# Regrouping the small scan products of an SSD block into three visits per head group

### What is the reference?

```python
proj = h @ w_in[l]                        # 512 x 1024 by 1024 x 10272
u, v, z, xbc, dt_raw, gate_a, gate_b = jnp.split(proj, offs, axis=-1)
y_b = ssd_branch(z, xbc, dt_raw, ...)     # conv of 4 taps, silu, scan, gate, norm

def step(state, inp):                     # scan over the 4 chunks
    x_c, a_c, B_c, C_c = inp
    cum = jnp.cumsum(a_c, axis=1)
    decay = jnp.exp(jnp.where(causal, seg, -jnp.inf))
    cb = jnp.einsum('bign,bjgn->bgij', C_c, B_c)
    y_intra = jnp.einsum('bgij,bghij,bjghp->bighp', cb, decay, x_c)
    y_inter = jnp.einsum('bign,bghpn->bighp', C_c, state) * jnp.exp(cum)[..., None]
    w_end = jnp.exp(last[:, None] - cum)
    new_state = state * jnp.exp(last)[..., None, None] + jnp.einsum(
        'bjgn,bjgh,bjghp->bghpn', B_c, w_end, x_c)
    return new_state, y_intra + y_inter
```

### What was edited?

A group's scan has visits at steps 2, 18 and 34. The first turns chunks 0 and 1 (banks 4 and 3), and takes the outputs of the previous group's chunks 2 and 3. The second has the state products of chunks 0 and 1, into two halves of bank 5, and turns chunks 2 and 3. The third has the state product of chunk 2 and the outputs of chunks 0 and 1. The last group runs 56 steps, with its last outputs at step 50. The steps of ScalarE and VectorE and the places of the row loads are renumbered; the scaled inputs `xw` of chunk 3, which nothing reads, are no longer made.

```diff
--- before.py
+++ after.py
@@ -321,7 +321,7 @@
             for jj in range(2):
                 turn(("z", 2 * g + jj), s_F, 6 * g + 5 + jj)
     ring[("v", 0, 0)] = (BK[6], s_dta, 8)
-    ring[("v", 1, 0)] = (BK[3], s_pc, 7)
+    ring[("v", 1, 0)] = (BK[3], s_xn, 32)
     for c, b in ((1, 1), (2, 2), (3, 0)):
         ring[("v", 0, c)] = (BK[b], *freed_by[b])
     for c, b, turn_no in ((1, 0, 3), (2, 1, 1), (3, 2, 2)):
@@ -524,7 +524,8 @@
         rows_after = {}
         for n in range(30):
             g, c = divmod(n, NC)
-            rows_after[(tile0[("cv", 4 * g + 4)] if g < 7 else tile0[("v", 0)]) + 5 + (10 * c + 10) // 8] = n + 2
+            t = (tile0[("cv", 4 * g + 4)] if g < 7 else tile0[("v", 0)]) + 5 + (1, 2, 5, 5)[c]
+            rows_after.setdefault(t, []).append(n + 2)
         mod_after = {tile0[name] + 2: q for q, name in enumerate(MODS)}
         for t in range(6, NT):
             load(t)
@@ -532,8 +533,8 @@
                 rows_out()
                 load_rows(0)
                 load_rows(1)
-            if t in rows_after:
-                load_rows(rows_after[t])
+            for n in rows_after.get(t, ()):
+                load_rows(n)
             if t in y_after:
                 if y_after[t] == 1:
                     y_rows_out()
@@ -958,30 +959,36 @@
             def turned(c):
                 n, sl = 4 * g + c, slice(c * 128, (c + 1) * 128)
                 pe.wait_ge(s_F, 6 * g + 4)
-                pe.wait_ge(s_xn, n) if n > 0 else pe.wait_ge(s_pc, 5)
+                pe.wait_ge(s_xn, n - 1) if n > 1 else pe.wait_ge(s_pc, 5)
+                bank = BK[4 - c % 2]
                 for j in range(3):
-                    pe.transpose(BK[4][:, j * 128:(j + 1) * 128], F[j][:, sl], ident[:, :])
-                pe.matmul(BK[4][:, 384:512], F[2][:, sl], F[3][:, sl], start=True, stop=True).then_inc(s_tr, 1)
+                    pe.transpose(bank[:, j * 128:(j + 1) * 128], F[j][:, sl], ident[:, :])
+                pe.matmul(bank[:, 384:512], F[2][:, sl], F[3][:, sl], start=True, stop=True).then_inc(s_tr, 1)
 
             def state_new(c):
                 n = 4 * g + c
                 pe.wait_ge(s_xn, n + 1)
-                pe.wait_ge(s_xw, n + 1)
+                pe.wait_ge(s_xw, 3 * g + c + 1)
                 if n > 0:
-                    pe.wait_ge(s_st, 3 * g + c)
-                pe.matmul(BK[5][:, 0:256], xn[n % 2][:, 256:384], xw[n % 2][:, :], start=True, stop=True).then_inc(s_sn, 1)
-
-            for s in range(48):
-                for c in range(NC):
-                    if s == 10 * c + 2:
-                        turned(c)
-                        if c > 0:
-                            state_new(c - 1)
-                        if c == 0 and g > 0:
-                            outputs(g - 1, 1)
-                        if c == 2:
-                            outputs(g, 0)
-                if (g, s) == (7, 42):
+                    pe.wait_ge(s_st, 3 * g + (0, 0, 2)[c])
+                pe.matmul(BK[5][:, c % 2 * 256:c % 2 * 256 + 256], xn[n % 2][:, 256:384], xw[n % 2][:, :], start=True,
+                          stop=True).then_inc(s_sn, 1)
+
+            for s in range(56 if g == 7 else 48):
+                if s == 2:
+                    turned(0)
+                    turned(1)
+                    if g > 0:
+                        outputs(g - 1, 1)
+                if s == 18:
+                    state_new(0)
+                    state_new(1)
+                    turned(2)
+                    turned(3)
+                if s == 34:
+                    state_new(2)
+                    outputs(g, 0)
+                if (g, s) == (7, 50):
                     outputs(7, 1)
                 yield
 
@@ -1599,14 +1606,15 @@
                 act.wait_ge(s_tr, n + 1)
                 if n >= 2:
                     act.wait_ge(s_M, n - 1)
-                act.activation(xn[n % 2][:, :], BK[4][:, :], ACTF.Copy).then_inc(s_xn, 1)
-
-            for s in range(48):
+                act.activation(xn[n % 2][:, :], BK[4 - c % 2][:, :], ACTF.Copy).then_inc(s_xn, 1)
+
+            for s in range(56 if g == 7 else 48):
                 for c in range(NC):
-                    if s == 10 * c + 3:
+                    if s == (3, 4, 19, 20)[c]:
+                        natural(c)
+                    if s == (5, 9, 36, 40)[c]:
                         decays(c, 0)
-                        natural(c)
-                    if s == 10 * c + 4:
+                    if s == (6, 10, 37, 41)[c]:
                         decays(c, 1)
                 yield
 
@@ -2316,6 +2324,7 @@
 
             def inputs_end(c):
                 n = 4 * g + c
+                v.wait_ge(s_xn, n + 1)
                 v.wait_ge(s_dtv, 8)
                 v.tensor_tensor(h4(xw[n % 2][:, :]), h4(xn[n % 2][:, 0:256]), colh(WE, c), ALU.mult).then_inc(s_xw, 1)
 
@@ -2337,40 +2346,40 @@
                                 ALU.mult).then_inc(s_ch, 1)
 
             def state_next(c):
-                n, to = 4 * g + c, state[c % 2]
-                v.wait_ge(s_sn, 3 * g + c + 1)
+                n, to, new = 4 * g + c, state[c % 2], BK[5][:, c % 2 * 256:c % 2 * 256 + 256]
+                v.wait_ge(s_sn, 3 * g + (2, 2, 3)[c])
                 if n > 1:
                     v.wait_ge(s_yi, 4 * g + (0, 0, 2)[c])
                 if c == 0:
-                    v.tensor_copy(to[:, :], BK[5][:, 0:256]).then_inc(s_st, 1)
+                    v.tensor_copy(to[:, :], new).then_inc(s_st, 1)
                 else:
                     v.wait_ge(s_st, 3 * g + c)
                     own(v.tensor_tensor(h4(to[:, :]), h4(state[(c - 1) % 2][:, :]), colh(EL, c), ALU.mult))
                     v.wait_ge(s_dve, nown)
-                    v.tensor_tensor(to[:, :], to[:, :], BK[5][:, 0:256], ALU.add).then_inc(s_st, 1)
-
-            for s in range(48):
+                    v.tensor_tensor(to[:, :], to[:, :], new, ALU.add).then_inc(s_st, 1)
+
+            for s in range(56 if g == 7 else 48):
                 for c in range(NC):
-                    if s == 10 * c + 4:
+                    if s == (4, 6, 35, 38)[c]:
                         inputs(c)
-                    if s == 10 * c + 5:
+                    if s == (5, 7, 22, None)[c]:
                         inputs_end(c)
-                    if s == 10 * c + 6:
+                    if s == (8, 12, 39, 43)[c]:
                         decayed(c)
-                    if s == 10 * c + 7 and c > 0:
+                    if s == (None, 9, 14, 45)[c]:
                         receivers(c)
-                    if s == 10 * c + 13 and c < NC - 1:
+                    if s == (20, 21, 38, None)[c]:
                         state_next(c)
-                if s in (24, 25):
-                    out_of(g, 0, s - 24)
+                if s in (36, 37):
+                    out_of(g, 0, s - 36)
                 if g > 0 and s in (4, 5):
                     out_of(g - 1, 1, s - 4)
                 if g > 0 and s in (6, 7):
                     gated(g - 1, s - 6)
-                if g == 7 and s in (44, 45):
-                    out_of(7, 1, s - 44)
-                if g == 7 and s in (46, 47):
-                    gated(7, s - 46)
+                if g == 7 and s in (52, 53):
+                    out_of(7, 1, s - 52)
+                if g == 7 and s in (54, 55):
+                    gated(7, s - 54)
                 yield
 
         def tile_steps(name, n, at=4):
```

### Where does the old version spend its time?

How to read it: one execution, slowest core, us unless ns; L and a number is a source line. 1 busy time by engine, 2 the same in 40 slices (tenths; PEclk the granted TensorE clock), 3 DMA queues, 4 the chain that set the end, 5 groups by cost and what they waited for, 6 DMA issues and landing times.

```text
span 1374.3 us, 24508 instructions
## 1 busy us (share of the span) xinstructions
PE 1355.8 (99%) x9502; PEld 1095.3 (80%) x9502; DVE 896.9 (65%) x1274; ACT 628.8 (46%) x1000; POOL 239.9 (17%) x254
## 2 busy tenths in 40 slices
PE   8999999999999999999999999999999999999998
PEld 5788888888887888878888888888888877777776
DVE  4687777887637867784668542334444686867865
ACT  4565555665454523332245432123433465545533
POOL 0000000000037889860022500000000000000220
PEclk9999999999999999999999999999999999999999
DMA  9445344444445676553333333333333232313221
GB/s 346 135 140 140 115 116 130 138 108 128 141 138 157 165 205 195 153 166 95 93 92 93 108 92 108 92 93 94 106 93 92 73 112 60 88 51 92 64 73 77
DMA packets 276009, 163.46 MB, mean 119 GB/s; under 512 B 6573, under 2 KB 264242, under 8 KB 275898
## 3 DMA queue, kind: packets, MB, share of 16 engines
q1 hardware_dynamic: 269530, 158.90, 39.7%
q10 hardware_dynamic: 6368, 3.00, 0.8%
HBM read 159.59 MB, written 2.29 MB: 118 GB/s over the span
## 4 chain that ended last, share of the span: by engine, by line
PE 86%; DVE 6%; ACT 3%; issue 2%; POOL 2%; DMA 1%; ACTq 0%; DVEq 0%; SPq 0%; POOLq 0%
PE PS L742 23%; PE PS L744 22%; PE PS L743 22%; PE PS L942 1%; PE PS L1019 1%; POOL mbuf L607 1%; PE PS L1020 1%; PE PS L1021 1%; PE PS L1354 1%; PE PS L1356 1%; PE PS L1355 1%; PE PS L1257 1%; PE PS L1268 1%; POOL mbuf L602 1%; PE PS L963 1%
## 5 line engine op out<-in xcount | busy, mean ns | idle before, releaser
L742 PE MATMUL PS<-Hh,whi 128*128 128x512 f32 x1096 | 442.8, 404 | 2.6 <-DVE wlo L2113 2.3
L744 PE MATMUL PS<-Hh,wlo 128*128 128x512 f32 x1096 | 427.7, 390 | 0.0
L743 PE MATMUL PS<-Hl,whi 128*128 128x512 f32 x1096 | 427.2, 390 | 0.0
L2113 DVE TENSOR_TENSOR wlo<-raw,whi 128x1024 fp32r<-128x1024 f32 (+2 forms) x211 | 271.8, 1289 | 117.5 <-ACT whi L1457 116.6
L1457 ACT ACTIVATE whi<-raw 128x1024 fp32r<-128x1024 f32 (+2 forms) x215 | 222.6, 1036 | 171.9 <-PE PS L744 121.4
L742 PEld LDWEIGHTS PS<-Hh,whi 128*128 128x128 f32 x1096 | 205.8, 188 | 54.4 <-issue 10.8
L744 PEld LDWEIGHTS PS<-Hh,wlo 128*128 128x128 f32 x1096 | 205.7, 188 | 44.1
L743 PEld LDWEIGHTS PS<-Hl,whi 128*128 128x128 f32 x1096 | 206.1, 188 | 39.6 <-issue 0.7
L602 POOL TENSOR_TENSOR mbuf<-mbuf,cact 128x1024 f32<-128x1024 f32 x32 | 67.4, 2107 | 413.0 <-DMA mbuf<-in_w_mod_dram 407.0
L607 POOL TENSOR_TENSOR mbuf<-mbuf 128x512 f32<-128x512 f32 x68 | 99.7, 1466 | 5.3
L742 PE MATMUL PS<-YBh,whi 128*128 128x512 f32 x256 | 99.6, 389 | 0.0
(11 more groups left out here) (484 smaller groups left out, 1960.2 us busy)
## 6 DMA issues: line engine op xcount, KB each, us to landing
raw<-in_w_in_dram SPq DMA_DIRECT2D x106, 512.0 KB, 3.9
raw<-in_w_ff_dram SPq DMA_DIRECT2D x64, 512.0 KB, 3.7
mbuf<-in_w_mod_dram SPq DMA_DIRECT2D x32, 512.0 KB, 3.9
crow<-cum_rows SPq DMA_DIRECT2D x32, 256.0 KB, 4.6
raw<-in_w_branch_ssm_dram SPq DMA_DIRECT2D x16, 512.0 KB, 3.7
wm<-in_w_mod_dram SPq DMA_DIRECT2D x6, 1024.0 KB, 9.6
erow<-exp_rows SPq DMA_DIRECT2D x24, 256.0 KB, 4.9
raw<-in_w_out_dram SPq DMA_DIRECT2D x9, 512.0 KB, 3.5
```

The source lines that it names most:

```text
L742: pe.matmul(bank[:, :], whi[s][:, k, :], xh[:, kk, :], start=kk == 0, stop=False)
L743: pe.matmul(bank[:, :], whi[s][:, k, :], xl[:, kk, :], start=False, stop=False)
L744: last = pe.matmul(bank[:, :], wlo[s][:, k, :], xh[:, kk, :], start=False, stop=t == end - 1 and k == (order or range(kt))[-1])
L2113: v.tensor_tensor(wlo[s][:, 0:kt, :], raw[s][:, 0:kt, :], whi[s][:, 0:kt, :].bitcast(F32), ALU.subtract).then_inc(s_wlo, 1)
```

### How long did it take before?

| what | value |
|---|---|
| time, median of 3 runs | 1377.33 us (1375.95 to 1377.88) |
| the profiled execution | 1375.54 us, its span 1374.3 us |
| TensorE matmul busy | 1355.8 us, 99% of the span |
| VectorE, ScalarE, GpSimd busy | 65%, 46%, 17% |
| granted TensorE clock | 0.999 of full speed |
| stretch 274 to 312 us, about one group | TensorE busy 38.00 of 38 us, VectorE 31.18, ScalarE 22.25 |
| what TensorE waited for, 60 to 520 us | two waits of over 1 us: 1.2 us and 1.1 us |

### Faster or slower?

Slower: a run takes 0.57% more time than it did.

The changed kernel takes 1383.29 us (median of 5, 1381.49 to 1385.79) against 1376.01 us for the kernel before (5 runs beside it): ratio 1.0057, 95% interval 1.0043 to 1.0071. It is slower, and the time lies outside the predicted range.

What follows compares the result with a forecast made beforehand. The prediction took TensorE to bound the kernel where the change acts: 1377.3 - 1.5 (returns) - 0.3 (entries) + 0.5 (stalls) = 1376.0 us, with a range of 1373.8 to 1380.5 us.

Steps and rivals of the forecast that it cites:

- about 6 us in seven groups: In the scan, VectorE stands waiting for the row of chunk 2's receivers, moved to step 14; largely affordable from 7 us idle per group.
- the next split then ends about 0.5 to 1 us before TensorE needs it: VectorE's split behind the row wait in a scan group still comes in time; 0.5 us allowed for stalls over all groups.
- the prediction's 292.6: Time in us when chunk 2's receivers' row lands in the group read: issued at 287.71, landing 4.9 us later.
- The strongest way named to a slower kernel: Held-up split misses its slice by 0.7 us in seven groups: 4.9 us against 1.8 saved, 1380.4 us; slower had chance 0.22.
- eight returns: One visit per group goes, eight in all; each return to dense matmuls costs TensorE 0.19 us, so 1.5 us saved.
- 0.3 for entries: Entering the eight dropped visits costs TensorE a little too, so 0.3 us more is saved.
- the term of 1.8 us: Saving on TensorE from eight fewer visits in the scan: 1.5 us for returns and 0.3 us for entries.
- TensorE bounds the scan: TensorE is busy without a gap through the scan, so only what it starts later or earlier counts.

### Why was the prediction wrong?

The prediction said 1376.0 us, the same time within 0.2%, which was 1.3 us less than the three runs it started from. The kernel became slower by 0.57%, in the medians 7.3 us. The main cause is twofold, and shown: VectorE waits for a row that is loaded too late for the step at which the change uses it, which makes weight splits late for TensorE in the scan (with the receivers of chunk 2 put later, and nothing else, the time fell from 1383.29 to 1379.14 us); and the last group of the scan ends later, which moves GpSimd's products onto VectorE's scaling of V (with that late end alone, the kernel before went from 1375.57 to 1379.23 us). With the receivers put later and GpSimd's third product held until that scaling and its splits were done, the changed kernel took 1374.63 us, against 1375.57 us of the kernel before, no difference clear of zero.

- **The row wait was foreseen, its margin was not there.** The prediction had VectorE stand about 6 us in seven groups, at the right place, since the row is issued behind the split of the step before. The trace after shows 5.3 to 6.9 us in all eight groups, and three shorter waits, 51.7 us in all. The step that failed was "the next split then ends about 0.5 to 1 us before TensorE needs it": in the group counted, the row came 19.85 us after the group's first visit (276.81 to 296.66), where the prediction's 292.6 is 18.21 us after the visit at 274.39, and TensorE started 0.71 us late. Three sizes make up these 1.6 us. The split ahead of the row ended 12.9 us after the visit instead of 12.2. The row was issued 1.6 us behind that split instead of 1.1, since the issue of the row of sums ahead of it took 1.10 us for 0.58. And it landed 5.3 us after issue where 4.9 was put in; over all rows that time was 4.3 to 8.4 us. A margin under 1 us on a transfer that varies by more than that is no margin. The strongest way named to a slower kernel, seven misses of 0.7 us, had this mechanism and came near its size: 4.9 us, less what the visits save, where holding GpSimd and leaving the row wait in gave 1380.91 us, 5.3 us over the kernel before. The misses were uneven: TensorE waited 0.3 to 1.9 us, in three groups of the changed kernel's profiled execution and in five with GpSimd held.

- **The late end was not looked at.** Together with the row wait it put the time well outside the range. The prediction counted the groups alike, put what follows the last one at nothing, and gave no reason. Its gating moved from steps 46 and 47 to 54 and 55. SyncE loads GpSimd's weights only after that, so GpSimd's first product started at 408.54 and no longer at 400.71, and its third met the four scalings of V, which took 6.08 us instead of 3.85, and the splits behind them. TensorE then stood 3.84 us at one tile, where it had stood 1.06 us before, and its granted clock was 0.50 for the matmuls behind, the lower of its two levels (1.2 GHz for 2.4), until about 427.5 us; their starts were 0.43 us apart for 0.23, another 1.5 us. With the late end alone the trace shows the same: a wait of 3.78 us, then a clock of 0.50. With GpSimd held the clock stayed at 1.00. The Trainium skill states, on the page "SBUF — State Buffer", section "Who interferes with whom", that VectorE and GpSimd share a pair of SBUF ports under an exclusive lock, that a VectorE instruction in a 2-port mode, which `tensor_scalar` can enter, and GpSimd block each other for a whole instruction, and that `tensor_tensor` with two SBUF inputs contends with GpSimd's reads. The trace agrees in the time: a scaling that took 0.74 us alone took 2.38 us beside a GpSimd product of 2.34 us, and ended 0.5 us behind that product; no run here shows the mode.

- **A visit has hardly a price of its own to save.** The prediction took 0.42 us between the first two dense starts after a visit, less the pace of 0.23, as the cost of returning, and counted eight returns, 1.5 us, and 0.3 for entries. But the visit it read ended in a state product, and the missing 0.19 us is the end of that product. In the changed kernel two state products stand first in a visit, and their cost shows by itself:

```profile
290.92 1.03 PE L974 MATMUL PS<-xw,xn 128*128 128x256 f32 x4
291.79 0.49 PE L965 MATMUL PS<-ident,cf 128*128 128x128 f32 x3
...
292.67 0.39 PE L966 MATMUL PS<-cf 128*128 128x128 f32 x2
292.81 0.48 PE L743 MATMUL PS<-Hh,whi 128*128 128x512 f32 x1
293.13 0.39 PE L744 MATMUL PS<-Hl,whi 128*128 128x512 f32 x1
```

  From 290.92 to 291.79 are 0.87 us for two products, 0.43 each, in two records of 256 columns; a visit that held one showed 0.25 us up to the next start and 0.19 behind it, the same 0.44. The Trainium skill, page "FP8 and Floating Point Precision", gives true FP32 four passes through the array; an estimate from it is 4 x 256 columns, which at the dense pace of 0.227 us for 512 columns are 0.45 us, if a dense product takes one pass. The trace agrees within 0.02 us. All visits together delayed the dense stream by 58.98 us before (33 visits) and 58.66 us after (25), worked out as the time from the last dense start ahead of a visit to the fifth behind it, less five paces of 0.2267 us. In the two kernels with the receivers put later, where TensorE waits for nothing in the scan, the same dense matmul gains 0.53 us on the kernel before between 70 and 400 us. So the term of 1.8 us was worth 0.3 to 0.5.

- **What was right.** TensorE bounds the scan, and the work moved to later steps otherwise fits: with the receivers put later TensorE had no wait between 76 and 400 us.

The share of each loss is known only roughly: 4.2 us came back with the receivers put later, and 6.3 us when GpSimd was held already; 2.4 us came back with GpSimd held, and 4.5 us when the receivers were later already; the late end cost 3.7 us by itself. In the profiled executions TensorE's waits in the scan were 1.8 us in one run and 6.1 us in another with the same scan. Why the row wait costs so unequally from one execution to the next stays open.

### What carries over to other kernels?

When work is moved to an earlier step, look for what its data are queued behind: here a row was loaded on a queue that first waited for VectorE, and VectorE, which used it a step later, stood still for the whole flight, 5.3 to 6.9 us in every group. Before counting a gap after a small matmul as the cost of switching, compare it with the same matmul elsewhere in the stream; it may be that matmul's own time. Follow the last round of a loop beyond its end: what starts on its completion, here loads for another engine, moves too, and may land on a path that was clear only by the old timing. Price a stall of TensorE with what follows it: here a wait of 3.84 us was followed by matmuls at half the clock.

### What did the runs show of the hardware?

A float32 product of 128 x 256 columns took 0.43 us of TensorE, of which the distance of its records to the next start shows only 0.25 when a dense product follows; the rest appears behind that product's first record. VectorE's scaling of 128 x 1024 float32 took 0.74 us alone and up to 2.38 us beside a GpSimd product reading SBUF. After TensorE had stood 3.84 us, its granted clock was 0.50 (1.2 GHz for 2.4) and dense products of 512 columns started 0.43 us apart for 0.23; from 428 us on the clock was 1.00 again. With GpSimd held, where TensorE stood 0.7 us at that place, it stayed at 1.00. Moving the start of GpSimd's work by some microseconds (400.71 to 405.96 us, with the late end alone) was enough to cost the kernel 3.7 us.
